# Three passes for the output projection, and a reordered query and key preparation, in a hybrid encoder layer

## What was changed

- The output projection splits `mergedT` and `wout` into rounded parts and remainders (rounding on ScalarE, remainder on VectorE) and makes three fp32r products in the place of one float32 product.
- The squares of queries and keys and their sums per head move from VectorE to ScalarE, one instruction a head.
- The doubling copies are gone. A head is turned by two products with the identity, one into the upper and one into the lower half of the rows of the result.
- Keys are turned and split first, ahead of the GLU; query tiles are turned and split one at a time, between the first head's maxima. The GLU's last product on VectorE moves behind the fourth maximum.
- The two halves of the keys of a row maximum use different halves of TensorE's rows (`KH` holds the keys twice).
- In the loop of extra rounds a block is stored before the next gather, and each of the eight weight slots waits for the block that used it last.
- In the last stage the first four gathers of a tile and the last four have semaphores of their own.

```diff
@@ -80,11 +80,19 @@
 MAX_STEPS = tuple(range(3, 3 + NT)) + (NT + 3,)
 WOUT_PARTS = ((0, 2), (2, 4), (4, NC))
 GATE_SPLITS = 2 * NC
+TAIL_SPLITS = GATE_SPLITS + NC + NT
 
 
 def block_of(e):
 
     return (TEAM + 1) * (e // TEAM) + 1 + e % TEAM
+
+
+def out_split(i=None, c=None):
+
+    if c is not None:
+        return GATE_SPLITS + 2 + c
+    return GATE_SPLITS + (1 if i == 0 else NC + 1 + i)
 
 
 def split_no(f=None, c=None):
...
         wh = [split_over("wh0", "wh0_at", [P, 2 * NC, P]), split_over("wh1", "wh1_at", [P, 2 * NC, P])]
         wl = [split_over("wl0", "wm0", [P, 2 * NC, P]), split_over("wl1", "wm1", [P, 2 * NC, P])]
+        wo_hi = [nc.alloc_sbuf_tensor_at("wo_hi0", [P, 5, D], F32R, offset=at["wm0"]),
+                 nc.alloc_sbuf_tensor_at("wo_hi1", [P, 3, D], F32R, offset=at["wh0_at"])]
+        wo_hi = [wo_hi[c // 5][:, c % 5, :] for c in range(NC)]
+        wo_lo = split_over("wo_lo", "wout", [P, NC, D])
+        m_hi = split_over("m_hi", "qk", [P, 2, NC, P])
+        m_lo = nc.alloc_sbuf_tensor_at("m_lo", [P, 2, NC, P], F32R, offset=at["qk"] + 2 * D * mybir.dt.size(F32))
         free_to(base)
 
...
@@ -442,10 +456,9 @@
             rounds = sp_.value_load(ends[0:1, 0:1], min_val=1, max_val=ROUNDS)
             with sp_.Fori(0, rounds) as m:
                 for k in range(RING):
-                    if k == 0 or k >= TEAM:
-                        n = PARTS + max(k - TEAM + 1, 0)
-                        free_from = sp_.value_load(rows[0:1, bass.ds(m + n * ROUNDS, 1)], min_val=1, max_val=MAXB)
-                        sp_.wait_ge(S("y_made"), free_from)
+                    free_from = sp_.value_load(rows[0:1, bass.ds(m + (PARTS + k) * ROUNDS, 1)], min_val=1,
+                                               max_val=MAXB)
+                    sp_.wait_ge(S("y_made"), free_from)
                     load_extra(PARTS * m + k, k)
...
+                tok = slice(P * i, P * i + P)
+                pool_.wait_ge(S("hi_done"), i + 1)
+                nc.gpsimd.tensor_copy(KB[0:HD, :, tok], KH[0:HD, :, tok]).then_inc(S("kb_done"), 1)
 
...
-                        .then_inc(S(f"ld_y{i % 2}"), 16)
+                        .then_inc(S(f"ld_y{i % 2}" if n % TOPK < TOPK // 2 else f"gathered{2 + i % 2}"), 16)
...
                 for k in range(LOOP):
                     t = LOOP * m + (MAIN + k)
                     pool_.wait_ge(S("xt_ready"), t + 3)
+                    store_y(t, k)
                     gather(t + 4, k)
-                    store_y(t, k % 2)
...
+            def square_qk(i):
+
+                own.wait()
+                for h in range(HEADS + KV):
+                    own.add(f(sqj[:, h], qk[:, i, HD * h:HD * h + HD], ACT.Square, accum_out=qkss[:, 0, i, h:h + 1]))
+
             def root_qk(half):
 
                 ts = slice(NT // 2 * half, NT // 2 * half + NT // 2)
-                act.wait_ge(S("qkss_ready"), half + 1)
+                own.wait()
                 f(qkss[:, 1, ts], qkss[:, 0, ts], ACT.Sqrt, scale=1.0 / HD, bias=EPS).then_inc(S("qkroot"), 1)
 
...
+                square_qk(i)
             for i in range(2, NT):
                 take_qkv(i)
-                if i == NT - 2:
-                    root_qk(0)
+                act.wait_ge(S("qkv_taken"), i + 1)
+                square_qk(i)
+                if i % 4 == 3:
+                    root_qk(i // 4)
...
-            root_qk(1)
...
+            act.wait_ge(S("qk_ready"), NT)
+            for i in range(NT):
+                tok = slice(P * i, P * i + P)
+                act.wait_ge(S("prep_ready"), i + 1)
+                src = psum[:, i % 2, :].rearrange("p (h t) -> p h t", t=P)
+                f(KH[:, :, tok], src[:, 0:KV, :], ACT.Copy)
+                f(KA[0:HD, :, tok], src[0:HD, 0:KV, :], ACT.Copy).then_inc(S("hi_done"), 1)
+
+            def q_hi(i):
+
+                tok = slice(P * i, P * i + P)
+                for part in range(2):
+                    n = NT + 2 * i + part
+                    act.wait_ge(S("prep_ready"), n + 1)
+                    src = psum[:, 4 + n % 4, :].rearrange("p (h t) -> p h t", t=P)
+                    f(QA[:, 4 * part:4 * part + 4, tok], src, ACT.Copy).then_inc(S("hi_done"), 1)
+
+            q_hi(0)
+            q_hi(1)
             act.wait_ge(S("ld_small"), 96)
             for k in range(4):
                 co, th = k // 2, k % 2
                 act.wait_ge(S("glu_ready"), k + 1)
                 f(sglu[:, co, HALF * th:HALF * th + HALF], psum[:, k, :], ACT.Sigmoid, bias=bglu[:, co:co + 1])\
                     .then_inc(S("glu_sig"), 1)
-
-            act.wait_ge(S("ssm_done"), 1)
-            for n in range(3 * NT):
-                i, part = n // 3, n % 3
-                tok = slice(P * i, P * i + P)
-                act.wait_ge(S("prep_ready"), n + 1)
-                src = psum[:, n % 4, :].rearrange("p (h t) -> p h t", t=P)
-                if part < 2:
-                    f(QA[:, 4 * part:4 * part + 4, tok], src, ACT.Copy).then_inc(S("hi_done"), 1)
-                else:
-                    f(KB[0:HD, :, tok], src[0:HD, 0:KV, :], ACT.Copy)
-                    f(KA[:, :, tok], src[:, 0:KV, :], ACT.Copy).then_inc(S("hi_done"), 1)
+            for i in range(2, NT):
+                q_hi(i)
...
+
+            def merged_hi(i):
+
+                if i >= 2:
+                    act.wait_ge(S("wo_ready"), i - 1)
+                f(m_hi[:, i % 2], mergedT[:, :, P * i:P * i + P], ACT.Copy).then_inc(S("split_hi"), 1)
+
+            merged_hi(0)
+            for k, (lo, hi) in enumerate(WOUT_PARTS):
+                act.wait_ge(S(f"ld_out{k}"), 16 if k else 32)
+                for c in range(lo, hi):
+                    f(wo_hi[c], wout[:, c, :], ACT.Copy).then_inc(S("split_hi"), 1)
+            merged_hi(1)
...
@@ -691,6 +732,8 @@
                     own.wait()
                     f(stat[:, 4, i:i + 1], stat[:, 3, i:i + 1], ACT.Sqrt, scale=1.0 / D, bias=EPS)\
                         .then_inc(S("root2"), 1)
+                    if i + 2 < NT:
+                        merged_hi(i + 2)
                 if i >= 1:
...
-                for i in range(NT // 2 * half, NT // 2 * half + NT // 2):
-                    dve.wait_ge(S("qkv_taken"), i + 1)
-                    tt(qtmp[:, i % 2, 0:QW + KVW], qk[:, i], qk[:, i], ALU.mult)
-                    own.wait()
-                    own.add(v.tensor_reduce(qkss[:, 0, i, :], heads(qtmp[:, i % 2, 0:QW + KVW]), AX_X, ALU.add))
-                own.wait()
-                v.engine_nop().then_inc(S("qkss_ready"), 1)
...
-            for k in range(4):
-                co_, th = k // 2, k % 2
-                cols = slice(HALF * th, HALF * th + HALF)
-                dve.wait_ge(S("glu_sig"), k + 1)
-                tt(ssmT[:, co_, cols], yT[:, co_, cols], sglu[:, co_, cols], ALU.mult)
-            own.wait()
-            v.engine_nop().then_inc(S("ssm_done"), 1)
-
-
-            for n in range(3 * NT):
-                i, part = n // 3, n % 3
-                if part == 0:
-                    for j in [0, 1] if i == 0 else [i + 1] if i + 1 < NT else []:
-                        if j >= 2:
-                            dve.wait_ge(S("prep_ready"), 3 * (j - 1) - 1)
-                        v.tensor_copy(qkd[:, j % 2, 0:HEADS], bcast(heads(qk[:, j, 0:QW]), 2, 2))\
-                            .then_inc(S("q_doubled"), 1)
+            for i in range(NT):
                 tok = slice(P * i, P * i + P)
-                dve.wait_ge(S("hi_done"), n + 1)
-                src = psum[:, n % 4, :].rearrange("p (h t) -> p h t", t=P)
-                if part < 2:
+                dve.wait_ge(S("hi_done"), i + 1)
+                src = psum[:, i % 2, :].rearrange("p (h t) -> p h t", t=P)
+                v.tensor_tensor(KA[HD:P, :, tok], src[HD:P, 0:KV, :], KH[HD:P, :, tok].bitcast(F32), ALU.subtract)\
+                    .then_inc(S("prep_taken"), 1)
+
+            def q_lo(i):
+
+                tok = slice(P * i, P * i + P)
+                for part in range(2):
+                    n = NT + 2 * i + part
+                    dve.wait_ge(S("hi_done"), n + 1)
+                    src = psum[:, 4 + n % 4, :].rearrange("p (h t) -> p h t", t=P)
                     hs = slice(4 * part, 4 * part + 4)
-                    ins = v.tensor_tensor(QB[0:HD, hs, tok], src[0:HD], QA[0:HD, hs, tok].bitcast(F32),
-                                          ALU.subtract)
-                else:
-                    ins = v.tensor_tensor(KA[HD:P, :, tok], src[HD:P, 0:KV, :], KA[HD:P, :, tok].bitcast(F32),
-                                          ALU.subtract)
-                ins.then_inc(S("prep_taken"), 1)
-
+                    v.tensor_tensor(QB[0:HD, hs, tok], src[0:HD], QA[0:HD, hs, tok].bitcast(F32), ALU.subtract)\
+                        .then_inc(S("prep_taken"), 1)
+
+            def glu_out():
+
+                for k in range(4):
+                    co_, th = k // 2, k % 2
+                    cols = slice(HALF * th, HALF * th + HALF)
```

(149 more changed lines are left out.)

## The program it belongs to

```python
xn = rmsnorm(h, g_mix)
q, k, v, u, gate_a, gate_s = split(xn @ w_in)          # 8 query heads, 2 key heads of 64
q = axial_rope(rmsnorm(q, q_norm)); k = axial_rope(rmsnorm(k, k_norm))
attn = softmax(q @ k.T / 8) @ v
y = gelu(d_skip * u + s5_scan(u, forward) + s5_scan(u, backward))
ssm = y * sigmoid(y @ w_glu + b_glu)
merged = sigmoid(gate_a) * (attn @ w_attn_up) + sigmoid(gate_s) * (ssm @ w_ssm_up)
h = h + merged @ w_out                                  # 1024 x 1024 x 1024
xf = rmsnorm(h, g_ffn)
h = h + shared_swiglu(xf) + top_8_of_64_experts(xf)     # expert width 128
h = h + sigmoid(rmsnorm(h, g_ple) @ w_ple_gate) * (p @ w_ple_proj)
out = rmsnorm(h, g_final)
```

## The kernel as it stood

| | us |
|---|---|
| median of three | 1730.64 |
| profiled execution, its own time | 1731.25 |
| its span in the trace | 1729.2 |
| TensorE busy | 1584.5 (92%) |
| VectorE busy | 791.9 (46%) |
| ScalarE busy | 407.5 (24%) |
| GpSimd busy | 239.9 (14%) |
| mean granted TensorE clock | 0.955 |

### Its profile

The page is one execution under the profiler, slowest core; times in us unless marked ns, Lnnn a source line. Parts: engine busy times, 40 slices in busy tenths (PEclk is TensorE's granted clock), DMA queues, the critical chain, the costliest instruction groups (busy, mean ns, idle before and its releaser), DMA issues.

```text
span 1729.2 us, 19037 instructions
## 1 busy us (share of the span) xinstructions
PE 1584.5 (92%) x7330; PEld 1026.8 (59%) x7330; DVE 791.9 (46%) x1314; ACT 407.5 (24%) x722; POOL 239.9 (14%) x337
## 2 busy tenths in 40 slices
PE   6999669999999999989989789999999999954997
PEld 5776544545557667645544356666776776733665
DVE  6659975666541211111158722232232323245885
ACT  4111343333330110101111112222222222231343
POOL 0000010000000000000000022222232322226540
PEclk9989879999999999999989899999999999986999
DMA  6591000000021011032260289999999999768771
GB/s 241 228 398 80 1 0 1 1 0 34 0 93 56 34 56 45 0 134 110 86 273 19 100 308 377 413 369 374 356 368 374 353 371 361 258 244 300 282 278 49
DMA packets 72025, 321.02 MB, mean 186 GB/s; under 512 B 12608, under 2 KB 14976, under 8 KB 61312
## 3 DMA queue, kind: packets, MB, share of 16 engines
q1 hardware_dynamic: 31344, 180.32, 27.2%
q0 software_dynamic: 33408, 110.13, 16.9%
q10 hardware_dynamic: 7184, 29.36, 4.3%
HBM read 241.09 MB, written 89.13 MB: 191 GB/s over the span
## 4 chain that ended last, share of the span: by engine, by line
PE 66%; issue 14%; DVE 9%; DMA 8%; POOL 1%; ACT 1%; SPq 0%; POOLq 0%; DVEq 0%; ACTq 0%
PE psum L1889 13%; PE psum L1907 7%; PE psum L1789 7%; PE psum L1714 6%; PE psum L1752 5%; DMA y_rows<-lp 5%; PE psum L1876 4%; PE psum L1768 3%; PE psum L1766 3%; PE psum L1767 3%; PE psum L1700 2%; PE psum L1730 2%; PE psum L1731 2%; PE psum L1826 2%; DVE h2pre L1505 1%
## 5 line engine op out<-in xcount | busy, mean ns | idle before, releaser
L1889 PE MATMUL psum<-wexp,xgT 128*32 128x256 f32 (+1 forms) x2176 | 296.0, 385 | 9.9 <-DMA wexp<-in_w_exp 9.9
L1889 PEld LDWEIGHTS psum<-wexp,xgT 128*32 128x32 f32 (+1 forms) x2176 | 229.5, 149 | 88.1 <-issue 41.9
L559 ACT ACTIVATE lp<-psum 128x512 f32<-128x512 f32 (+1 forms) x164 | 70.8, 438 | 372.2 <-PE psum L1889 202.1
L1907 PE MATMUL psum<-wexp,lp 128*32 128x512 f32 (+1 forms) x544 | 156.4, 607 | 0.0
L1714 PE MATMUL psum<-pexp,vaug 128*128 128x512 f32 x256 | 132.2, 598 | 0.0
L1789 PE MATMUL psum<-wout,mergedT 128*128 128x512 f32 x256 | 114.4, 607 | 5.2 <-DMA wout<-in_w_out 5.2
L559 ACT ACTIVATE pexp<-psum 128x512 f32<-128x512 f32 x128 | 76.4, 597 | 157.5 <-PE psum L1731 157.5
L833 DVE TENSOR_TENSOR sg<-sg,psum 128x512 f32<-128x512 f32 x32 | 20.6, 684 | 201.4 <-ACT sg L559 201.4
L1127 DVE TENSOR_REDUCE smax<-psum 128x1 f32<-128x1024 f32 x64 | 78.0, 1224 | 61.8 <-PE psum L1700 61.8
L1766 PE MATMUL psum<-xh,wh 128*128 128x512 f32 x256 | 105.9, 414 | 0.0
L1455 DVE COPY lp<-psum 128x512 f32<-128x512 f32 x82 | 56.5, 689 | 107.5 <-DMA y_rows<-lp 89.0
(11 more groups left out here) (288 smaller groups left out, 2360.2 us busy)
## 6 DMA issues: line engine op xcount, KB each, us to landing
wexp<-in_w_exp SPq DMA_DIRECT2D x72, 1536.0 KB, 10.4
y_rows<-lp POOLq DMA_DIRECT2D x82, 512.0 KB, 10.3
y_rows<-const ACTq DMA_DIRECT2D x1, 28672.0 KB, 77.8
wm<-in_w_merge SPq DMA_DIRECT2D x8, 1408.0 KB, 6.0
htile<-in_x SPq DMA_DIRECT2D x8, 512.0 KB, 3.6
h_rows<-htile SPq DMA_DIRECT2D x8, 512.0 KB, 2.6
hn_rows<-hntile SPq DMA_DIRECT2D x8, 512.0 KB, 2.6
wpg<-in_w_ple_gate SPq DMA_DIRECT2D x16, 256.0 KB, 11.4
```

The costliest lines, as they stand in the source:

```text
L559: return nc.scalar.activation(out_, in_, func, **kw)
L1889: ins = mm(psum[own_rows, 2 + b, 0:2 * F], xgT[:, b, c, own_rows], wexp[:, slot, 2 * F * c:2 * F * c + 2 * F], start=(c == 0), stop=(c == ...
L1907: ins = mm(psum[own_rows, 4 + 2 * b + nh, :], hidT[:, b, own_rows], wexp[:, slot, at:at + HALF], start=True, stop=True)
```

## A guess before measuring

TensorE was taken to bound the kernel from the attention on, VectorE ahead of it, gathers and VectorE behind the expert blocks. Terms of -20, -9, -12, -8 and -8 us sum to -57 us: 1674 us, between 1657 and 1690.

## Timing with the edit

New time over old: 0.9694, so faster.

The changed kernel took 1673.68 us (median of four, 1672.49 to 1685.19), the kernel before 1728.81 us beside it: a ratio of 0.9694 (95% interval 0.9652 to 0.9736), 55 us faster. The forecast was 1674 us, between 1657 and 1690. The profiled execution is the slowest of the four (1685.19 us, span 1683.5), so two executions are set against the one before: this one and another of the same kernel, profiled later (1674.61 us, span 1672.9). Stages are cut at the first or last product or addition of the line that begins or ends them. Times are in us.

What follows compares the result with a forecast made beforehand.

Steps and rivals of the forecast that it cites:

- The projection, forecast -20 us: Output projection: three fp32r passes make a token tile in 10.9 us, not 13.74; 22.7 us over eight tiles, less 2.3.
- The start, until the first weights are split: Start of the output projection: about 2.3 us lost until the first slice of weights is split.
- Ahead of the attention, forecast -9 us: Before the attention: VectorE loses squares and doubling copies; some is lost again as the GLU queues behind the keys; -9 us.
- gains of 13.2 us and of 0.7 us a tile: VectorE ahead of the attention: squares and sums, 8 x 1.65 = 13.2 us, and doubling copies, about 0.7 us a tile.
- Maxima on row halves, forecast -12 us: In the attention: two 64-row products per maximum run side by side; 56 of them at 0.23 us give -12 us.
- The loop of extra rounds, forecast -8 us: Behind the main blocks: loads start up to three blocks earlier; -8 us from 9.9 us weight wait and queued stores.
- Half signals, forecast -8 us: Waits for gathered rows: half signals let additions start four gathers sooner; -8 us of 21.4 us of such waits.
- The strongest way to a slower kernel: Merge and projection: clock of 0.83 instead of 0.99 costs 73 us, about 1747 us; chance of a slower kernel 0.02.

## Review

### Why the prediction was right, and which of its terms were not

The main cause: the kernel is 55 us faster because less work, or less waiting, is left on the engine that each stage waits for, in four places. Each was put back alone. The output projection as one float32 product instead of three fp32r ones cost 17.2 us; both halves of a row maximum on the same rows of TensorE cost 16.2 us; the squares back on VectorE cost 13 to 16 us; one signal instead of two for eight gathered rows, with the old loop of extra rounds, cost 14.3 us. These add up to 61 to 64 us, 6 to 9 us more than was measured. A loss inside the change, the GLU's new place, accounts for 5 us or more of that; the rest is within what medians of four executions tell, since two medians of the changed kernel differ by 2.7 us.

- **The projection, forecast -20 us.** Right in mechanism and in size. The pitch of a token tile fell from 16.4 to 13.59 us, the 2.8 us that were worked out from products of the merge, and all eight tiles had it: from the first product to the last it took 103.9 us, against 126.3 us with the float32 product put back. The start, until the first weights are split, cost 2.4 to 3.1 us, forecast 2.3 (a pause of 7.53 us in the place of 5.2 us). The part cost only 17 us when it was put back, since the router's last 32 products then ran at a granted clock of 1.00 and took 3.68 us, where they take 6.93 us at 0.50 both in the changed kernel and in the kernel before. No run shows why. The three passes pay because one float32 product takes 0.86 us (13.79 us for 16 of them) and three fp32r products of the same size 0.69 us. The Trainium skill, in "FP8 and Floating Point Precision" under "TensorE Precision Notes", says that true FP32 takes four passes through the array. The trace comes near it: 0.862 us are 3.8 times the 0.227 us of one fp32r product (48 of them in 10.9 us).
- **Ahead of the attention, forecast -9 us.** The size was right (the attention began 7 to 9.5 us sooner) and was made up as forecast: a gain of VectorE, partly lost to the GLU. But the forecast named gains of 13.2 us and of 0.7 us a tile, took 9 us, and so left some 10 us for the loss without working it out: that the size was met is in part luck. The squares alone were worth 13.1 us by their durations and 12 to 14.5 us by where the attention began. All the rest of the new preparation together (no doubling copies, keys first, the GLU behind them, queries beside the maxima) cost 5 us: with the squares back on VectorE and all else new, the attention began at 260.7 us against 255.7 us before. With the GLU moved into TensorE's gap ahead of the keys it began at 241.3 us, 5 to 8 us sooner than in the changed kernel. So the loss was the GLU's 7.1 us of products between keys and maxima, and the rest, the dropped copies among it, gained 3 us at most.
- **Maxima on row halves, forecast -12 us.** Right in mechanism, a little too small: the attention took 212.0 to 213.4 us, against 226.0 us with this one edit undone and 226.3 us before. TensorE has no gap there (209.06 us busy in 209.20), so each of the 56 pairs gives its 0.23 us back in full. The Trainium skill, in "TensorE: Matmul & The Clock Gate" under "Part 3: Packing small matmuls", says that products in different row tiles overlap and that the second adds about 4 ns. The trace agrees as to the saving: the pair is shorter by 0.23 us, which is one whole product. It does not agree as to the pair's length: 0.43 us pass until the next product, 0.2 us more than the estimate of 0.23 us and 4 ns.
- **The loop of extra rounds, forecast -8 us.** This step was wrong in size. The wait for weights fell from 9.9 us (11.3 us with the old waits put back) to about 7 us, not to nothing, and the experts' blocks took 536.5 us before and 536.0 and 535.8 us after. The forecast counted nearly all of the wait, and stores behind gathers as well. Both stood on the chain that ended last in the kernel before (a store of 16.83 us, a load of 12.21 us). In the changed kernel the load took 9.2 to 9.3 us, and in one of its two executions a store of 17.25 us was still there. TensorE's waits for weights, gathered rows and VectorE's copies in these blocks fell together only from 16.4 to about 15 us. What failed is the step from a wait on the chain to time in full.
- **Half signals, forecast -8 us.** Right in mechanism, and the total agrees. The first addition came 11.8 us behind the first gather with two signals and 18.3 us behind it with one; four gathers, 1.3 us apart, are 5.2 us of that. VectorE's wait for the rows of that buffer fell from 21.4 to 8.2 us. With the signals and the loop put back, 4.9 us returned before the first addition and 3.7 us after it, 8.6 us in all. That 8 of 21.4 us of waiting would reach the end was taken and not worked out.
- **The strongest way to a slower kernel, named with the forecast, was a lower clock in the merge and the projection.** It did not come: the granted clock was 0.99 in the merge, as before, 0.95 and 0.96 in the projection against 0.95 before, and 1.00 in its first tiles behind the start (728 to 761 us). Its mean over the profiled executions was 0.959 and 0.963 against 0.955 before.

The time was met within 1 us, and that is luck in part. In the profiled execution that came nearest to the forecast, the loop gave 7 us less than forecast. The maxima gave 2 us more, the projection with its start 1 us more, and a stage in which the change moves no work (from the router to the first expert product) was 3 us shorter, while in the other execution it was 2 us longer. The kernel before was also 1728.81 us in the comparison and not 1730.64 us.

### What to carry to other kernels

Price a change by the stage it lies in and by which engine has no gap there. The 13 us of squares counted in full because VectorE paced that stage (33.4 us busy in the 35 us up to 205 us). The 3 us less of waiting for weights in the loop hardly counted, since another wait of the same blocks grew by 2 to 3 us. When work is put into another order, look for what now stands alone: an independent product that used to run beside another engine's work (here the GLU) belongs in the gap, not behind it. A forecast whose sum comes out right should still be tested part by part, since one part here was a loss inside a gain. And when a part is put back, compare the stages behind it too: here a few products at another clock hid 3 of its 20 us.

### What the runs showed of the hardware that was not expected

- Two products of 64 rows took 0.66 us until the next product on the same half of TensorE's rows, and 0.43 us on different halves, where a 128-row product of as many columns follows another every 0.23 us. Some 0.2 us a pair remain in both cases, and no run here says where they come from.
- The same 32 router products took 6.93 us at a granted clock of 0.50 and 3.68 us at 1.00. Of six profiled executions with the three passes five show 6.93 us and one 4.54 us; with the float32 product it was 6.93 us in the kernel before and 3.68 us where that product was put back; no run here says what decides it.
- The same kernel reached the first expert product at 972.0 us in one execution and at 960.4 us in another, with the same 536 us of experts' blocks behind it. One total alone would have been off by as much as a whole term of the sum.
- ScalarE's sum of squares over 64 columns is two instructions, 0.24 us and 0.19 us long, and one head follows the other every 0.24 us, so ten heads cost 2.4 us a tile: slower than VectorE's 1.65 us for the tile. It delayed nothing that the traces show, because ScalarE had room there (13.8 us busy in the 35 us up to 205 us).
